# Encoder block on eight cores: piece order, slots, buffers, tables and final scale changed

**Profiler page.** How to read it: one execution, slowest core, us unless ns; L and a number is a source line. 1 busy time by engine, 2 the same in 40 slices (tenths; PEclk the granted TensorE clock), 3 DMA queues, 4 the chain that set the end, 5 groups by cost and what they waited for, 6 DMA issues and landing times.

```text
span 861.0 us, 6888 instructions; the slowest of 8 cores (849.0 to 861.0 us)
## 1 busy us (share of the span) xinstructions
PE 672.5 (78%) x2944; PEld 288.7 (34%) x2944; DVE 217.5 (25%) x276; ACT 96.5 (11%) x151; POOL 58.0 (7%) x54
## 2 busy tenths in 40 slices
PE   6899998999979999799876666666666666666664
PEld 4677332876623334463221111111111111111111
DVE  3666778784661022100010000000000000000001
ACT  2212321131103211010010000000000000000010
POOL 1523202021200000010000000000000000000000
PEclk9999999999998999999999999999999999999998
DMA  9999999969999999999999999999999999999993
GB/s 245 263 321 298 331 304 347 343 218 300 277 326 343 341 336 344 334 334 341 343 343 343 335 339 347 341 339 340 343 344 339 337 342 347 338 340 333 347 340 110
DMA packets 40043, 277.17 MB, mean 322 GB/s; under 512 B 4763, under 2 KB 4796, under 8 KB 7500
## 3 DMA queue, kind: packets, MB, share of 16 engines
q1 hardware_dynamic: 38208, 269.26, 93.3%
q0 software_dynamic: 1616, 7.39, 3.3%
q10 hardware_dynamic: 188, 0.08, 0.1%
HBM read 276.44 MB, written 0.26 MB: 321 GB/s over the span
## 4 chain that ended last, share of the span: by engine, by line
DMA 57%; PE 34%; DVE 4%; issue 2%; ACT 2%; SPq 1%; POOL 1%; DVEq 0%; ACTq 0%
DMA slot<-weights 53%; PE ps L469 10%; PE ps L520 9%; PE ps L480 4%; DMA xg_all<-x_all_t 2%; PE ps L565 2%; DMA decay_sb<-decay 2%; PE ps L836 2%; PE ps L876 2%; PE ps L603 1%; PE ps L641 1%; PE ps L553 1%; PE ps L658 1%; PE ps L695 1%; PE ps L705 1%
## 5 line engine op out<-in xcount | busy, mean ns | idle before, releaser
L480 PE MATMUL ps<-slot,xf_t 128*64 128x512 f32 x704 | 170.5, 604 | 95.4 <-DMA slot<-weights 95.4
L469 PE MATMUL ps<-slot,h_ff 128*64 128x512 f32 x352 | 85.2, 604 | 50.2 <-DMA slot<-weights 46.1
L520 PE MATMUL ps<-xg_all,slot 128*128 128x256 f32 x512 | 116.2, 386 | 5.4 <-DVE xg_all L1208 4.7
L480 PEld LDWEIGHTS ps<-slot,xf_t 128*64 128x64 f32 x704 | 43.5, 136 | 215.0 <-DMA slot<-weights 143.2
L520 PEld LDWEIGHTS ps<-xg_all,slot 128*128 128x128 f32 x512 | 98.4, 194 | 26.1 <-issue 6.7
L469 PEld LDWEIGHTS ps<-slot,h_ff 128*64 128x64 f32 x352 | 22.3, 136 | 112.5 <-DMA slot<-weights 63.9
L1516 DVE TENSOR_TENSOR ffn_product<-ps,par 128x384 f32<-128x384 f32 x11 | 6.1, 558 | 187.7 <-PE ps L924 187.7
L1527 DVE TENSOR_TENSOR h_ff<-ps,gate_silu 128x128 f32<-128x128 f32 x11 | 3.2, 293 | 177.8 <-ACT gate_silu L1150 177.8
L1144 ACT ACTIVATE gate_val<-ps,rstd_masked 128x512 f32<-128x512 f32 x11 | 7.6, 688 | 360.1 <-PE ps L480 360.1
L469 PE MATMUL ps<-slot,o_t 128*64 128x512 f32 x128 | 29.6, 599 | 8.6 <-DMA slot<-weights 8.6
L469 PE MATMUL ps<-slot,y_t 128*64 128x512 f32 x128 | 30.2, 617 | 0.4 <-DVE y_t L1312 0.4
(11 more groups left out here) (194 smaller groups left out, 533.3 us busy)
## 6 DMA issues: line engine op xcount, KB each, us to landing
slot<-weights SPq DMA_DIRECT2D x251, 1024.0 KB, 32.9
mem_sb<-mem_n POOLq DMA_DIRECT2D x1, 2048.0 KB, 15.1
xg_all<-x_all_t SPq DMA_DIRECT2D x3, 512.0 KB, 15.2
w_filt_sb<-w_filt POOLq DMA_DIRECT2D x6, 256.0 KB, 9.9
slot<-weights SPq DMA_DIRECT2D x2, 512.0 KB, 9.3
decay_sb<-decay SPq DMA_DIRECT2D x1, 1024.0 KB, 24.2
skip_sb<-skip POOLq DMA_DIRECT2D x4, 256.0 KB, 9.6
decay_sb<-decay POOLq DMA_DIRECT2D x1, 1024.0 KB, 15.9
```

Source lines behind the costliest of these rows:

```text
L469: mm = pe.matmul(ps[rows(g), banks + b, :], stationary, w[:, c:c + HALF], start=start, stop=stop)
L480: mm = pe.matmul(ps[rows(g), bank, :], stationaries(k, g), w[:, c:c + HALF], start=start and k == 0, stop=stop and k == 1)
L520: mm = pe.matmul(ps[:, bank + t // 2, (t % 2) * S:(t % 2 + 1) * S], w[:, c:c + P], xg_all[:, 4 * q + k, :], start=(q == 0 and k == 0 and t ...
```

**Starting point.**

| what | before |
|---|---|
| median of 3 runs | 862.86 us (861.1 to 881.76) |
| the profiled execution's own time | 862.77 us |
| its span in the profile, slowest core | 861.0 us (cores 849.0 to 861.0) |
| busy: PE, DVE, ACT, POOL | 78%, 25%, 11%, 7% |
| bytes by DMA, mean rate | 277.17 MB, 322 GB/s |
| rate in 280 to 560 us | 340 GB/s at a DMA share of 1.00 |
| chain that ended last | DMA 57%, PE 34%, DVE 4% |
| decay tables, own rows, final gain | 2 x 1024 KB, 512 KB, 2 x 256 KB |

**Task.**

```python
h = rms_norm(x, g_mix); p = h @ w_in                     # x 256 x 2048, w_in 2048 x 5120
y_conf  = conformer_conv_group(p[:, :2048], ...)         # GLU, 31 taps, LayerNorm, silu
z, x1, x2 = conv3(p[:, 2048:])                           # 1024 channels each
for o in range(2):                                       # two-sided filters of length 256, by FFT
    z = (x1, x2)[o] * fft_conv(z, k2[:, o], skip[o])
x = x + concat([y_conf, z]) @ w_out
x = x + cross_attention(rms_norm(x), rms_norm(mem), w_q, w_k, w_v, w_o)
x = x + conv_glu_ffn(rms_norm(x), w_ffn_up, w_ffn_down)  # 2048 -> 2 x 5632 -> 2048
return rms_norm(x, g_final)
```

**Change tried.** The x2 pieces move from ahead of x1's projection to among its pieces, and W_out's first pieces stand otherwise among them. Eleven slots serve from the start, and a slot where the filter's decay, weights and odd half lay joins at piece (3, 2); the joining places of the others move. To make room, buffers are moved or shared: `folded_back` lies on `both`, `cross` on `odd`, one `turned` in place of two, the conformer's products are made tile by tile. The decay table has three rows in place of four, the own rows and the final gain are loaded for 34 of 64 rows of each half. The first loads are packed into fewer DMAs. At the end the product with the final gain is made ahead of the scale by 1/rms, and the scale's two halves go to VectorE and ScalarE, with a store from each queue.

```diff
-LATE = [("proj", 0), ("out", 0), ("proj", 1), ("out", 1), ("proj", 2), ("proj", 3), *(("out", k) for k in range(2, 16))]
-LATE0 = X1_PROJ0 + 4
+LATE = [("x2", 0), ("x2", 1), ("proj2", 0), ("x2", 2), ("proj2", 1), ("x2", 3), ("x2", 4), ("proj2", 2), ("x2", 5), ("x2", 6), ("x2", 7),
+        ("proj2", 3), ("proj3", 0), ("out", 0), ("proj3", 1), ("out", 1), ("out", 2), ("proj3", 2), ("out", 3), ("proj3", 3),
+        *(("out", k) for k in range(4, 16))]
+LATE0 = X20
...
-SLOTS_AT = (0, 8, 16, 24, 32, 40, 48, 56, 69, 208, 103, 111, 77, 135, 85, 143, 93)
-FIRST_SLOTS = 10
-JOINING = {out_piece(6): (SPECTRUM0, SPECTRUM1), WINDOW_PIECE: (WINDOW,), out_piece(11): (TOKENS0,), out_piece(14): (FIRST_HALF,),
-           Q0: (TOKENS1,), Q0 + 7: (SECOND_HALF,)}
+SLOTS_AT = (0, 8, 16, 24, 32, 40, 48, 56, 68.5, 207.25, 154.75, 184.75, 102.5, 110.5, 76.5, 134.5, 84.5, 142.5)
+FIRST_SLOTS = 11
+LAST_PIECE = {FIRST_SLOTS - 1: K0 + 3, FILTER: K0 + 3}
+JOINING = {proj_piece(3, 2): (FILTER,), out_piece(10): (SPECTRUM0, SPECTRUM1), out_piece(12): (TOKENS0,), Q0: (FIRST_HALF,),
+           Q0 + 4: (TOKENS1,), Q0 + 8: (SECOND_HALF,)}
...
             # SyncE: first loads
-            sp.dma_start(xg_all[:, 0:2, :], x_all_t[:, 0:2, :]).then_inc(first_tokens_landed, 16)
-            sp.dma_start(slots[0][:, 0:PIECE // 2], weights[0][:, 0:PIECE // 2]).then_inc(first_piece_landed, 16)
-            sp.dma_start(xg_all[:, 2:4, :], x_all_t[:, 2:4, :]).then_inc(x_landed[0], 16)
+            sp.dma_start(first_sb[:, :], first_in).then_inc(first_landed, 16)
+            sp.dma_start(xg_all[:, 2:4, :], x_first_t[:, 0:2, :]).then_inc(x_landed[0], 16)
             sp.dma_start(slots[0][:, PIECE // 2:PIECE], weights[0][:, PIECE // 2:PIECE]).then_inc(landed[0], 16)
-            load_tokens(1)
+            sp.dma_start(xg_all[:, 4:8, :], x_first_t[:, 2:6, :]).then_inc(x_landed[1], 16)
             load_piece(1)
-            sp.dma_start(xg_win[:, :, :], x_win_t).then_inc(x_win_landed, 16)
-            load_tokens(2)
+            sp.dma_start(x_tok[:, 8 * S:KT * S + KT * WIN], x_rest_t).then_inc(x_landed[2], 16)
             load_piece(2)
-            load_tokens(3)
...
             # TensorE, after the GLU pieces
-            for q in range(8):
-                x2_piece(q)
-                if q == 1:
-                    turn_half(u_tok, 5, u_turned)
-                elif q == 3:
-                    filter_spectrum(3)
+            x2_piece(0)
+            x2_piece(1)
+            turn_half(u_tok, 5, u_turned)
+            project(2, 0)
+            x2_piece(2)
+            filter_spectrum(3)
+            project(2, 1)
+            x2_piece(3)
             filter_energy(3)
+            channel_sum(0)
+            x2_piece(4)
+            channel_sum(1)
+            transform(0)
+            project(2, 2)
+            x2_piece(5)
+            x2_piece(6)
+            transform(1)
+            x2_piece(7)
+            project(2, 3)
+            turn_half(x2_tok, 3, x2_turned)
+            transform_back(0)
...
-            project(2, 0)
-            turn_half(x2_tok, 4, x2_turned)
-            project(2, 1)
-            channel_sum(0)
-            transform(0)
-            channel_sum(1)
-            project(2, 2)
-            transform(1)
-            project(2, 3)
-            transform_back(0)
             project(3, 0)
             out_rows(0)
+            project(3, 1)
             transform_back(1)
             turn(2)
-            project(3, 1)
             out_rows(1)
+            out_rows(2)
             transform(2)
             project(3, 2)
+            out_rows(3)
             project(3, 3)
-            out_rows(2)
+            out_rows(4)
             transform_own(2)
...
             # VectorE: taps tile by tile; order around the spectra
-            multiply_real(1)
             scale_projection(2)
+            multiply_real(1)
             multiply_imaginary(1)
...
             # GpSimd: own rows, final gain
-            pool.dma_start(xs[:, :], x_own).then_inc(own_landed, 16)
+            for g in range(2):
+                pool.dma_start(xs[g * WIN:g * WIN + LIVE, :], x_own[g]).then_inc(own_landed, 16)
...
             # the end, VectorE
-                dve.scalar_tensor_tensor(out=y_out[:, half], in0=xs[:, half], scalar=rstd[:, 0:1], in1=g_final_sb[:, half],
-                                         op0=ALU.mult, op1=ALU.mult).then_inc(y_done, 1)
+                dve.tensor_tensor(y_gained[:, half], xs[:, half], g_final_sb[:, half], ALU.mult).then_inc(y_gain_done, 1)
+            dve.wait_ge(row_root_done, 3)
+            dve.reciprocal(rstd[:, 0:1], root1[:, 0:1]).then_inc(rstd_ready, 1)
+            dve.tensor_scalar(y_out[:, 0:HALF], y_gained[:, 0:HALF], rstd[:, 0:1], None, ALU.mult).then_inc(y_done, 1)
+            # and ScalarE
+            act.activation(y_out[:, HALF:2 * HALF], y_gained[:, HALF:2 * HALF], ACT.Copy, scale=rstd[:, 0:1]).then_inc(y_act_done, 1)
```

More of the change, by code:

```diff
@@ L106, in slot_plan @@
     for i in range(PIECES):
-        free = list(JOINING.get(i, ())) + free
+        free = list(JOINING.get(i, ())) + [slot for slot in free if i <= LAST_PIECE.get(slot, i)]
         slot = free.pop(0)
@@ L110, in slot_plan @@
         uses[slot], last[slot] = uses.get(slot, 0) + 1, i
-        if slot != WINDOW:
-            free.append(slot)
+        free.append(slot)
     return plan
@@ L136, in view, with block_program @@
     return bass.AP(ap.tensor, ap.offset, [ap.ap[0], *dims])
-def block_program(nc, weights, x_all_t, x_win_t, x_own, mem_n, params, g_final, mlp_in, w_inner, w_filt, skip,
+def block_program(nc, weights, first_in, x_first_t, x_rest_t, x_own, mem_n, params, g_final, mlp_in, w_inner, w_filt, skip,
                   decay, dft, idft, idft_own, ident_c, fold_c, out):
@@ L152, in block_program @@
         par = at("par", 64, [P, PARAM_COLS])
-        ident = at("ident", 67, [P, P])
-        ones = at("ones", 67.5, [P, P])
-        fold = at("fold", 68, [P, P])
+        ident = at("ident", 66.5, [P, P])
+        ones = at("ones", 67, [P, P])
+        fold = at("fold", 67.5, [P, P])
         (eps, sums, root1, rstd, rstd_masked, score_scale, peak, shift, total, inv_total, mem_sums, mem_total, mem_root,
-         mem_rstd) = (at(n, 68.5 + i / 32, [P, 4]) for i, n in enumerate(
+         mem_rstd) = (at(n, 68 + i / 32, [P, 4]) for i, n in enumerate(
@@ L228, in block_program @@
[L228 to L234, removed]
+        x_tok = at("x_tok", 76.5, [P, KT * S + KT * WIN])
+        xg_all = x_tok[:, 0:KT * S].rearrange("p (k s) -> p k s", k=KT)
@@ new lines, in block_program @@
+        xg_win = x_tok[:, KT * S:KT * S + KT * WIN].rearrange("p (k s) -> p k s", k=KT)
+        xs = at("xs", 92.5, [P, 1024])
+        turned = at("turned", 96.5, [P, 4, S])
+        rstd_all = at("rstd_all", 100.5, [P, ALL])
+        ln_root = at("ln_root", 102, [P, LIVE])
+        ln_inv = at("ln_inv", 102.25, [P, LIVE])
+        tile_sum = [at(f"tile_sum{n}", (207.0625, 101.75)[n], [P, LIVE]) for n in range(2)]
+        spec = [at(f"spec{o}", 102.5 + 16 * o, [P, 2, 2, HY]) for o in range(2)]
@@ new lines, in block_program @@
+        squares = [at(f"squares{i}", 102.5 + 5 * i, [P, 4, ALL]) for i in range(4)]
+        first_sb = at("first_sb", 122.5, [P, 2 * S + PIECE // 2])
+        v_tok = [at(f"v_tok{half}", 134.5 + 8 * half, [P, 2, HALF]) for half in range(2)]
+        x1_tok = [at(f"x1_tok{half}", 138.5 + 8 * half, [P, 2, HALF]) for half in range(2)]
+        square_sum = at("square_sum", 144.5, [P, ALL])
+        proj = at("proj", 150.5, [P, 4, S])
+        tap_product = at("tap_product", 150.5, [P, LIVE, TAPS])
@@ new lines, in block_program @@
+        short_product = at("short_product", 150.5, [P, 8, LIVE, SHORT])
+        taps = at("taps", 162.75, [P, 4, HALF])
+        folded = at("folded", 170.75, [P, 4, HALF])
+        decay_sb = at("decay_sb", 178.75, [P, 3, HALF])
+        w_filt_sb = at("w_filt_sb", 184.75, [P, 2, HALF])
+        filter_odd = at("filter_odd", 188.75, [P, 2, HALF])
+        hidden = at("hidden", 194.75, [P, 2, 264])
+        k_norm = at("k_norm", 202, [P, HALF])
+        skip_sb = at("skip_sb", 204, [P, HALF])
@@ new lines, in block_program @@
+        mlp_sb = at("mlp_sb", 170.75, [FEATURES, S + MLP])
+        w_inner_sb = at("w_inner_sb", 172, [MLP, 3, MLP])
+        angle = at("angle", 172.75, [P, S])
+        turns = at("turns", 173.75, [P, S])
+        dft_sb = at("dft_sb", 197, [P, 4, P])
+        idft_sb = at("idft_sb", 199, [P, 4, P])
+        idft_own_sb = at("idft_own_sb", 201, [P, 2, 2, WIN])
+        both = at("both", 162.75, [P, 2, 2, HALF])
+        folded_back = at("folded_back", 162.75, [P, 2, 2, HALF])
+        odd = at("odd", 170.75, [P, 2, HALF])
@@ new lines, in block_program @@
+        cross = at("cross", 170.75, [P, 2, HALF])
+        product = at("product", 174.75, [P, 2, 2, HALF])
+        own_tok = [at(f"own_tok{i}", 204 - 2 * i, [P, HALF]) for i in range(2)]
```

(112 more changed lines are left out.)

197 lines of the change are left out of this document (68 added, 129 removed).

**Outcome.** New time over old: 0.9912, so faster.

The kernel after takes 0.9912 of the time before, 95% interval 0.9892 to 0.9933: 7.6 us of 864.2 us, between 5.8 and 9.3 us. The mean of the five is 856.7 us. The forecast was 848.5 us, 14.4 us less than 862.9 us.

A forecast was written before the change was run, and what follows sets the result against it. Weights were taken to bound the kernel, TensorE where the change acts: 862.9 - 10 (starved stretch) - 3 (fewer bytes) - 1 (tail) = 848.9 us. It predicted 848.5 us, range 840 to 859.

The forecast's parts named there:

- the tail: At the kernel's end: final product off the path, last scale split over two engines, some 1 us gained of 0.75 us plus store.
- the step that should have given 10 us: At the projections: the first starved stretch nearly goes, some 4 us stay around the last two projection pieces; gain 10 us.
- TensorE bounds that stretch: From 149.90 us, eight projection pieces at 6.9 us each, against 3.05 us per load, hold TensorE; two added pieces give 6 us.
- The starved bytes add up to 14.6 us: Three starved stretches at 222, 295 and 277 GB/s lose 7.4 + 3.1 + 4.1 = 14.6 us against 343 GB/s.
- TensorE starts the projections 4 us sooner: Just ahead of the projections: with x2 pieces spread among them, TensorE's weight wait shrinks and they start about 4 us sooner.
- The strongest way to the slower side: At channel sums and transform 0: TensorE waits some 15 us for VectorE, giving 868 us; no chance of its own given.
- The spectrum slots no longer hold up the queue: In the loading queue: two spectrum slots join four output pieces later, their data long multiplied, and stop delaying it; no size.
- Startup may give a few tenths: At the kernel's start: possibly a few tenths of a us more, outside the sum of 848.9 us.
- 1.0 MB fewer bytes give 3 us: Two decay loads lose 256 KB each, own rows and final gain about 240 KB each: 3 us at 343 GB/s.
- The deeper lead fits the 16 slots left at 409 us: Where TensorE and weights next come together, at 409 us, the deeper lead should fit the 16 slots; no size given.

**Why the prediction was wrong.**

The direction, the place and the tail were right, the size was not: 14.4 us were forecast, 7.6 us measured (5.8 to 9.3). The main cause of what was gained is the room for weights: two more slots, and later places at which the two slots under the filters' spectra join. With both taken back on one chip, and three quarters of the attention's score products left out on either side, the core median rose from 856.0 to 862.0 us, against 864.8 us for the whole kernel before, so some 6 of 9 us hang on that room; which of its two parts gives how much was not tried. The main cause of what was missing is the step that should have given 10 us: TensorE did not come to the projections 4 us sooner, and the stretch from 172 to 236 us, in which the transfers starve because the slots are full and TensorE is slower than the weights, stayed for the most part.

- **TensorE bounds that stretch, a projection piece takes it 6.9 us, two further pieces of room are worth 6 us.** This held, with the reserve that the room was taken back together with the joining places. TensorE had no gap from 160 to 236 us. With the room taken back the kernel was 6.0 us slower on one chip with the score products cut, and 5.0 us across two chips with them whole.
- **The starved bytes add up to 14.6 us.** The terms come to 7.4 + 3.1 + 4.0 = 14.5 us, from one core; the mean of the eight is (343 - 262) x 64 / 343 = 15.1 us.
- **TensorE starts the projections 4 us sooner, because x2 pieces no longer stand ahead of them.** This failed. TensorE stood idle 4.5 us (mean of the cores) between 120 and 160 us before the change, for weights, and that wait went; but it now reaches the channel sum before VectorE has the sums ready, and stands for 3.2 us. At the end of the fifth projection piece 1.5 us were left (194.0 against 195.5 us, medians of the cores). Even these are the packed first loads' doing: with those as before, TensorE ended the piece at 196.7 us, and the kernel before on the same chip at 196.4 us. The order by itself is worth 2.3 us there (with the x2 pieces put first again 197.5 instead of 195.2 us, and a core median 2.0 us higher). The strongest way to the slower side named just this wait, with 15 us.
- **The starved stretch nearly goes, some 4 us stay: a gain of 10 us.** This is the step that failed in the sum, and the one before is part of it. By bytes at 343 GB/s the stretch lost 15.1 us before and (343 - 280) x 64 / 343 = 11.8 us after. In weights the stream's lead over the kernel before was 3.8 us at its start, 6.3 us at its end and 7.4 us at 370 us: it won 3.6 us, not 10. The prediction nowhere has the stream arriving sooner. It did, by 3.8 us, and so it filled the slots sooner: in both kernels the load of piece 48 waits for TensorE to use up the fifth projection piece, and went out at 195.9 us before and at 194.3 us after (cores 7 and 4); until then the stream of the kernel after nearly stood still (from 188 to 196 us a DMA share of 0.08 on core 4, 0.08 to 0.38 on the eight). At that point the lead is TensorE's 1.6 us and no more. What the stream is ahead behind it comes from the slots that are free next: piece 51 went out at 197.3 us instead of 209.2 us.
- **The spectrum slots no longer hold up the queue.** This held: the wait of the loading queue for the product of the spectra fell from 6.4 to 0.4 us.
- **Startup may give a few tenths.** It gave more. With the first loads and the filter weights' rows put back as they were, the stream was 2.8 us behind at 172 us, TensorE 1.9 us at the fifth projection piece, and the core median 1.0 us above the kernel after (on another chip) and 2.8 us above the same kernel with the score products cut (on the same chip), so they are worth between 1 and 3 us.
- **1.0 MB fewer bytes give 3 us.** Half of those bytes, the decay tables, are loaded ahead of the stretch, where the slots fill anyway; only what is saved behind it, 0.5 MB or 1.4 us, could count in full. This is an argument from the places of the loads: the bytes alone were not tried.
- **The tail gives 1 us.** It did: 8.9 us from the last weight's landing to the end became 7.9 us.
- **The deeper lead fits the 16 slots left at 409 us.** It didn't quite. TensorE uses no weight piece from 349 to 377.6 us, while it makes scores and the products of probabilities, and loads go on. With the longer lead the slots fill, and on all eight cores the DMA share at 375 to 385 us fell from 0.99 or more to between 0.69 and 0.91. With three quarters of the score products left out it was 0.95 or more again, and the same cut did nothing to the kernel before. In weights 7.4 - 5.0 = 2.4 us of lead went there on the first chip. In time this was not shown: on one chip the kernel took as long with the score products (core median 856.4 us) as without (856.0 us).

Put together, as an estimate from these figures: the lead in weights of 5.0 us at 410 us and the 1.0 us of the tail make 6.0 us, against 5.4 us between the two profiled spans and 7.6 us between the launches.

The steady rate that all this is counted in, 340 to 346 GB/s on the first chip with eight cores loading, was moved by none of the changes. The Trainium skill ("HBM Reference", Specifications) gives about 358 GB/s to each of two cores that share a memory domain and both stream; the trace, at a DMA share of 1.00, stays a little below it.

**What to carry to other kernels.**

Where a stream of weights runs through a fixed number of slots and one engine is slower than the stream for a while, the stream's place in that stretch is the engine's place plus the slots that are free by then. Count as gain only what moves the engine, adds a slot (or frees one sooner), or saves bytes behind the stretch; what hurries the stream ahead of it counts as far as it brings the engine forward too, here 1.9 of 2.8 us. Any step-by-step reckoning must start from the stream's new arrival, and when a wait for weights is taken from the engine, look for the wait that stands right behind it. Then follow the lead on to every later place where the engine uses no weights, since a longer lead fills the slots there.

**What the runs showed of the hardware.**

- With all of the change the mean rate of the first 43 us rose from 263 to 295 GB/s on the first chip; with the packed first loads and the filter weights' rows of 4 KB both undone it was 279 against 291 GB/s on one other chip, so they give 12 GB/s of some 32, and the rest was not traced. The Trainium skill ("DMA: Bandwidth & Descriptors", Bandwidth) advises transfers of 1 MiB and more; the trace agrees in direction, as the tokens went from five transfers of 256 to 512 KB and a window of 512 KB to one of 1.5 MB with smaller ones ahead. Which of the two parts did it was not tried.
- Chips differ by some 0.8% on the same kernel: the core medians of the kernel before are 857 us on the first (one launch) and 865 us on two others, with steady rates from 410 to 840 us of 341 GB/s on the first and, with the score products cut, 338 GB/s on one of the others.
- A kernel's slowest core lies mostly 3 to 8 us above its core median, as much as the whole gain here. Bytes moved up to a given time, averaged over the cores, told the kernels apart more finely than the launches' times did: two executions of programs that are the same up to 351 us, on two chips, had moved 71.76 and 71.86 MB at 236 us.
